# Queries and keys stored as high and low planes by the projections, and attention loops written with constants, in a two-layer streaming encoder step

## The chip, the core and the metric

The kernel runs on one core of a Trainium2 chip. The core has five engines with a queue of their own each: TensorE (PE; its weight loads are listed as PEld), VectorE (DVE), ScalarE (ACT), GpSimd (POOL) and SyncE (SP), which here issues every DMA. They wait for each other through semaphores. The time is the device time of one execution in microseconds (us). The kernel before takes 3953.59 us, the median of three runs (3952.23 to 3955.97).

## The reference

One step of an encoder with two layers, 1024 prompt frames and 8 running streams of 16 new frames over 2048 past ones, width 1024, everything in float32. What is computed, cut to what matters here:

```python
# layer 0: group A (sliding window, learned sinks) and group B (differential) side by side
qa, ka, va, qb, kb, vb = split(h @ w_in)          # rope on qa, ka, qb, kb
scores = einsum(q, k) * SCALE                     # SCALE = 64 ** -0.5
p = softmax(where(mask, scores, NEG_INF))         # A: with a sink; B: p0 - lam * p1
# layer 1: group C (forgetting attention, 16 heads, causal)
scores = einsum(q, k) * SCALE + cq - ck           # c = cumsum of the log forget values
o = einsum(softmax(scores), v)
# after each: x += rmsnorm(o @ w_out); x += rmsnorm(swiglu(rmsnorm(x)))
```

The keys, values and forget values of the new frames are outputs as well.

## The kernel before

A product of float32 numbers is made of three in a reduced float32 (`F32R`): a value is split into its rounded part (high) and the rest (low), and high x high, high x low and low x high are summed. For scores over 64 dimensions the high and the low part of the key stand above each other in one operand of 128 partitions (`k_both`), so that two products are enough.

The program is a row of stages with a barrier of all engines between them. Each owns its buffers:

- `abp` (`project_ab`): norm, the input projection of layer 0, rope; rows of keys and values go to the outputs, and queries and keys are turned (`tz`), copied (`cols`, L285) and stored in `qkt_ab` as columns of float32.
- `pa`, `pb` (`prompt_attention`): the prompt frames of group A (4 trips, two heads each) and of group B (4 trips, two halves of a head each).
- `sa` (`sample_window`), `sb` (`sample_attention`): the streams' frames of A and B; `sb` reads 8 units of 8 MB of cache.
- `abm` (merge), `f` (feed-forward), then `c` (`project_c`), which stores `qkt_c` and the decays `ck` and `neg_c8`; `pc` (prompt attention of C, 8 trips), `sc` (sample attention of C, 16 units), `cm`, `f`.

A trip of `prompt_attention` has 16 units: the 8 query tiles of the head e = 0, then those of e = 1, in the order 0, 2, 4, 6, 7, 5, 3, 1, so that in `pb` and `pc` tile t reads t + 1 key tiles (in `pa`, a window, at most 2). PE's order in a trip is written out: for each j, `score(j + 3)`, `turn(j + 1)` (the probabilities transposed) and `attend(j)` (times the values). Past unit 15 `score` goes on in the next trip: `score` of unit 16, which is the next trip's first, stands between `attend(12)` and `turn(14)`. DVE finds the maximum of each unit (L1045), scales and negates it (L1053, in `pa` L1050), copies half of the transposed groups and divides; ACT takes the exponential (L982) and copies the other half. ACT and DVE split queries and keys as they come from memory (`split_high` L971, `split_low` L1026 and L1030), in units 0 to 2 and 8 to 10 of a trip.

There are two buffers for queries and keys and two for values, one per e. The first `score` of a head, r = 0, waits for the splits of its queries and keys and for its values. SP's order in a trip i decides when they are fetched:

```python
            for i in range(trips - 1):
                for e in range(2):
                    sp.wait_ge(lo_split, 2 * (2 * i + e) + 2)
                    sp.wait_ge(hi_split, hi_steps * (2 * i + e + 1))
                    load_qk(i + 1, e)
                ...
                for e in range(2):
                    sp.wait_ge(pv_done, 4 + units * i + TILES_P * (e + 1))
                    load(i + 1, e)
                    store(i, e)
```

The raw buffers are free once split, so both `load_qk` of a trip go out early in it, and `load` (the values, L811) of e = 0 follows when unit 7 has been attended. The loops of `prompt_attention` on PE, ACT and DVE (`Fori`, all trips but the last) and those of `sample_attention` (all unit pairs but the first) are loops in the program, with addresses and waits from registers.

Of the kernel before, what the change touches and what calls it, by code (L numbers as in the profile page):

```python
# [25 lines left out]
P = 128  # L26
D = 1024
# [76 lines left out]
AB_ROWS = (KA, 0, VA, VA + 512)  # L104


def project_ab(nc, name, x_tile, gain, w, tables, qkt, v, k_rows_out, v_rows_out, direct):
# [9 lines left out]
    q_v = qkt.rearrange("(j p) n -> p j n", p=P)  # L117
    with Stage(nc, name) as st:
# [9 lines left out]
        cols = st.sb("cols", [P, 2, wide // P, P])  # L128
# [5 lines left out]
         whi_done, wlo_done, mm_done, z_done, cos_done, sin_done, rot_done, turned_done, cols_done) = (  # L134
# [3 lines left out]
                 "rot_done", "turned_done", "cols_done"))  # L138
# [19 lines left out]
        def key_stores(s):  # L158
            c, t = steps[s]
            return k_rows_out(c, t, zc[:, s % 2, 0:AB_TURNED[c]]) if s < roped else []  # L160

# [6 lines left out]
        def _(sp):  # L168
# [24 lines left out]
            for s, (c, t) in enumerate(steps):  # L193
# [11 lines left out]
                if 3 <= s < roped + 3:  # L205
                    r = s - 3
                    cr, tr = steps[r]
                    sp.wait_ge(cols_done, r + 1)
                    blocks = AB_TURNED[cr] // P
                    sp.dma_start(q_v[:, AB_ROWS[cr] // P:AB_ROWS[cr] // P + blocks, tr * P:(tr + 1) * P],  # L210
                                 cols[:, r % 2, 0:blocks]).then_inc(cols_stored[r % 2], 16)
# [5 lines left out]
            for s in (roped - 2, roped - 1):  # L217
                sp.wait_ge(k_stored[s % 2], stored_by(key_stores, s))
                sp.wait_ge(cols_stored[s % 2], 16 * (s // 2 + 1))
# [34 lines left out]
        def _(act):  # L254
# [25 lines left out]
            def columns_out(r):  # L280
                blocks = AB_TURNED[steps[r][0]] // P
                act.wait_ge(turned_done, r + 1)
                if r >= 2:
                    act.wait_ge(cols_stored[r % 2], 16 * (r // 2))
                act.activation(cols[:, r % 2, 0:blocks], tz[:, r % 2, 0:blocks], ACT.Copy).then_inc(cols_done, 1)  # L285

            for i in range(len(steps) + 4):
# [7 lines left out]
                if i >= 4:  # L295
# [3 lines left out]
                    if 3 <= s < roped + 3:  # L299
                        columns_out(s - 3)  # L300
# [4 lines left out]
        def _(dve):  # L305
# [18 lines left out]

            def rotate(s):
# [3 lines left out]
                if s >= 2:  # L329
                    dve.wait_ge(turned_done, s - 1)  # L330
# [9 lines left out]
            for i in range(1, len(steps) + 4):  # L340
# [9 lines left out]
                if i >= 4:  # L350
                    s = i - 4
                    c, t = steps[s]
                    if s < roped:
                        rotate(s)
                    for k in split_at(c, t):
# [3 lines left out]
        def _(pe):  # L359
# [25 lines left out]
            def turn(r):  # L385
                pe.wait_ge(rot_done, r + 1)
                if r >= 2:
                    pe.wait_ge(cols_done, r - 1)
                for j in range(AB_TURNED[steps[r][0]] // P):
# [2081 lines left out]
```

## Time and profile before

| | us |
|---|---|
| median of three runs | 3953.59 |
| profiled execution, its own time | 3951.05 |
| its span, first to last instruction | 3949.3 |
| PE busy in the span | 3560.1 (90%) |
| PE weight loads | 3116.8 (79%) |
| DVE busy | 1686.9 (43%) |
| ACT busy | 1248.5 (32%) |
| POOL busy | 257.6 (7%) |

The mean granted clock of TensorE is 0.954 of full speed. The stages follow each other at about these times: `abp` 0 to 277, `pa` to 404, `pb` to 580, `sa` to 636, `sb` to 845, `abm` to 985, `f` to 1870, `c` to 2203, `pc` to 2525, `sc` to 2945, `cm` to 3090, `f` to 3949. PE is the engine with most work everywhere but in `pa`, where DVE's busy time is the larger. A share of busy time says little across such stages: what a stage pays for is read from the waits inside it.

In the rows below a group of instructions names its line, engine, operation and tiles; a wait names who waited, for whom, the total, how often and the longest. A line number of a helper can serve several stages, and the tile's prefix (`pa_`, `pb_`, `pc_`, `sb_`, `sc_`) tells the stage.

### The profile page before, as it was taken

How to read it: one execution, taken by the hardware profiler on the slowest of the kernel's cores; microseconds unless marked ns; L12 is line 12 of the kernel's file. 1: busy time of each engine (PE TensorE's matmuls, PEld its weight loads, DVE VectorE, ACT ScalarE, POOL GpSimd, SP SyncE). 2: the span in 40 equal slices, each digit the busy share in tenths (PEclk: the TensorE clock that was granted, in tenths of full speed). 3: DMA queues.
4: the chain of work that ended last, by engine and by line, in shares of the span. 5: the costliest groups of instructions: out<-in, count | busy, mean ns of one | idle time of the engine just before them, and what ended most of it. 6: DMA issues, size and time to landing. Idle time of an engine off the chain costs nothing. (4 is left out here: it accounts for less than half of the span.)

```text
span 3949.3 us, 63233 instructions
## 1 busy us (share of the span) xinstructions
PE 3560.1 (90%) x23365; PEld 3116.8 (79%) x23365; DVE 1686.9 (43%) x3085; ACT 1248.5 (32%) x2296; POOL 257.6 (7%) x340
## 2 busy tenths in 40 slices
PE   8988776879899999996999799788879799999997
PEld 7867674657899999995899788655558799999997
DVE  4318773445333423336210488544434243333334
ACT  4226442443222121113221455445543212111111
POOL 2310000003100000004000000000002100000003
PEclk9997896989999999998999899899999899999999
DMA  4243425962311111112552434499973311111102
GB/s 157 85 120 88 100 68 198 374 222 100 89 40 42 34 51 42 32 43 92 145 158 80 105 86 107 158 345 348 348 257 143 94 36 49 42 32 53 42 21 102
DMA packets 379193, 466.99 MB, mean 118 GB/s; under 512 B 87136, under 2 KB 234352, under 8 KB 378544
## 3 DMA queue, kind: packets, MB, share of 16 engines
q1 hardware_dynamic: 379072, 465.39, 37.4%
q8 instruction: 75, 1.23, 0.1%
q14 instruction: 46, 0.38, 0.0%
HBM read 395.43 MB, written 70.80 MB: 118 GB/s over the span
## 5 line engine op out<-in xcount | busy, mean ns | idle before, releaser
L2171 DVE TENSOR_TENSOR f_gated<-f_gated,f_up 128x384 f32<-128x384 f32 x132 | 73.2, 554 | 739.9 <-ACT f_gated L2104 739.9
L2270 PE MATMUL f_gate<-m_ht_hi,f_w_hi 128*128 128x384 f32 x1056 | 354.6, 336 | 25.8 <-DVE f_w_lo L2163 25.8
L2195 DVE TENSOR_TENSOR f_y<-f_y,f_down 128x512 f32<-128x512 f32 x396 | 269.7, 687 | 229.3 <-PE f_down L2283 229.2
L2270 PE MATMUL f_gate<-m_ht_hi,f_w_lo 128*128 128x384 f32 x1056 | 354.2, 335 | 0.0
L2270 PE MATMUL f_gate<-m_ht_lo,f_w_hi 128*128 128x384 f32 x1056 | 354.2, 335 | 0.0
L2270 PE MATMUL f_up<-m_ht_hi,f_w_lo 128*128 128x384 f32 x1056 | 352.7, 334 | 0.0
L2270 PE MATMUL f_up<-m_ht_hi,f_w_hi 128*128 128x384 f32 x1056 | 352.7, 334 | 0.0
L2270 PE MATMUL f_up<-m_ht_lo,f_w_hi 128*128 128x384 f32 x1056 | 352.7, 334 | 0.0
L2283 PE MATMUL f_down<-f_wo_hi,f_act_hi 128*128 128x512 f32 x792 | 312.6, 395 | 10.6 <-DVE f_y L2195 9.2
L2283 PE MATMUL f_down<-f_wo_lo,f_act_hi 128*128 128x512 f32 x792 | 309.2, 390 | 0.0
L2283 PE MATMUL f_down<-f_wo_hi,f_act_lo 128*128 128x512 f32 x792 | 309.1, 390 | 0.0
L2104 ACT ACTIVATE f_gated<-f_gate 128x384 f32<-128x384 f32 x132 | 65.0, 493 | 684.5 <-PE f_up L2270 684.3
L2270 PEld LDWEIGHTS f_gate<-m_ht_hi,f_w_hi 128*128 128x128 f32 x1056 | 199.4, 189 | 27.4 <-issue 26.6
L2270 PEld LDWEIGHTS f_gate<-m_ht_lo,f_w_hi 128*128 128x128 f32 x1056 | 199.3, 189 | 0.8
L2270 PEld LDWEIGHTS f_gate<-m_ht_hi,f_w_lo 128*128 128x128 f32 x1056 | 199.2, 189 | 0.0
L2270 PEld LDWEIGHTS f_up<-m_ht_hi,f_w_lo 128*128 128x128 f32 x1056 | 198.2, 188 | 0.0
L2270 PEld LDWEIGHTS f_up<-m_ht_hi,f_w_hi 128*128 128x128 f32 x1056 | 198.2, 188 | 0.0
L2270 PEld LDWEIGHTS f_up<-m_ht_lo,f_w_hi 128*128 128x128 f32 x1056 | 198.2, 188 | 0.0
L2283 PEld LDWEIGHTS f_down<-f_wo_hi,f_act_hi 128*128 128x128 f32 x792 | 149.2, 188 | 52.6 <-DVE f_y L2195 18.9
L2283 PEld LDWEIGHTS f_down<-f_wo_hi,f_act_lo 128*128 128x128 f32 x792 | 148.9, 188 | 31.6
L2283 PEld LDWEIGHTS f_down<-f_wo_lo,f_act_hi 128*128 128x128 f32 x792 | 149.1, 188 | 29.4
L2113 ACT ACTIVATE f_wo_hi<-f_raw_o 128x2048 fp32r<-128x2048 f32 x22 | 42.2, 1919 | 405.2 <-PE f_down L2283 405.2
(393 smaller groups left out, 7354.3 us busy)
## 6 DMA issues: line engine op xcount, KB each, us to landing
sc_kc<-in_cache_c_k SPq DMA_DIRECT2D x64, 1024.0 KB, 14.6
sc_vc<-in_cache_c_v SPq DMA_DIRECT2D x64, 1024.0 KB, 10.1
f_raw<-in_w_ffn_in SPq DMA_DIRECT2D x88, 512.0 KB, 5.0
sb_kc<-in_cache_b_k SPq DMA_DIRECT2D x32, 1024.0 KB, 13.9
sb_vc<-in_cache_b_v SPq DMA_DIRECT2D x32, 1024.0 KB, 12.0
f_raw_o<-in_w_ffn_out SPq DMA_DIRECT2D x22, 1024.0 KB, 6.5
f_raw<-x SPq DMA_DIRECT2D x18, 512.0 KB, 4.1
abp_raw<-in_w_ab_in SPq DMA_DIRECT2D x32, 256.0 KB, 2.9
```

Source lines behind the costliest of these rows:

```text
L2104: act.activation(silu[:, b], gate[:, q, 0:gw], ACT.Silu).then_inc(silu_done, 1)
L2113: act.activation(wo_hi[:], raw_o[:], ACT.Copy).then_inc(ohi_done, 1)
L2171: dve.tensor_tensor(prod[:, b], silu[:, b], up[:, q, 0:gw], ALU.mult).then_inc(prod_done, 1)
L2195: dve.tensor_tensor(part, part, down[:, half, :], ALU.add).then_inc(added, 1)
L2270: last = pe.matmul(acc[:, q, 0:gw], a[:, s, k, u, :], b[:, k, token], start=(k == 0 and j == 0), stop=(k == KT - 1 and j == 2))
L2283: last = pe.matmul(down[:, half, :], a[:, s, t * P:(t + 1) * P], b[:, s, half * 512:(half + 1) * 512], start=(n == 0), stop=(n == 5))
```

## The change

The projections store queries (already scaled) and keys as two planes each, high and low, of the prompt frames only; the samples' queries go unsplit to a small tensor of their own. ACT's copy of the turned columns becomes the rounding copy, a new DVE operation makes the low plane, and SP stores two planes instead of one. The prompt attentions load the planes straight into the operands (six loads of 64 x 1024 and, in `pc`, one of the decays, instead of four and in `pc` six), so that the raw buffers, `split_high` and `split_low` go. What frees an operand's buffer is now the last score that reads it. The maximum is negated by its own instruction (`negate=True`), with no scale left to apply; in `pa` a minimum with the sink stays. In `sc` the decays are loaded as operands and ACT's copy of them goes. The `Fori` loops of the attentions become Python loops. In `c` a buffer of zeros shares the place of the past forget values and is cleared after they were turned.

```diff
 project_ab, new on DVE (and its like in project_c)
+            def columns_low(s):
+                r, blocks = turn_of[s], AB_TURNED[steps[s][0]] // P
+                dve.wait_ge(cols_done, r + 1)
+                if r >= 2:
+                    dve.wait_ge(cols_stored[r % 2], cols_stored_by(r - 2))
+                dve.scalar_tensor_tensor(out=cols_lo[:, r % 2, 0:blocks], in0=tz[:, r % 2, 0:blocks], scalar=scale_of(s),
+                                         in1=cols_hi[:, r % 2, 0:blocks].bitcast(F32), op0=ALU.mult,
+                                         op1=ALU.subtract).then_inc(colslo_done, 1)
...
 project_c
             make_identity(pool, ident, setup)
+            pool.wait_ge(past_turned, 4)
             pool.memset(zeros[:], 0.0).then_inc(zero_done, 1)
...
 prompt_attention, SP
             def load_qk(i, e):
-                for part in (slice(0, DH), slice(DH, P)):
-                    sp.dma_start(k_raw[part, e], qkt[bass.ds(k_rows(i, e), DH), 0:PROMPT]).then_inc(qk_loaded[e], 16)
-                    sp.dma_start(q_raw[part, e], qkt[bass.ds(q_rows(i, e), DH), 0:PROMPT]).then_inc(qk_loaded[e], 16)
-                if ck is not None:
-                    sp.dma_start(kc_raw[0:DH, e], qkt[bass.ds(k_rows(i, e), DH), 0:PROMPT]).then_inc(qk_loaded[e], 16)
-                    sp.dma_start(kc_raw[DH:DH + 2, e], ck[bass.ds(2 * i + e, 1)].rearrange(
+                k, q = bass.ds(k_rows(i, e), DH), bass.ds(q_rows(i, e), DH)
+                upper, lower = slice(0, DH), slice(DH, P)
+                sp.dma_start(k_both[upper, e].bitcast(F32), hi[k]).then_inc(qk_loaded[e], 16)
+                sp.dma_start(q_hi[upper, e].bitcast(F32), hi[q]).then_inc(qk_loaded[e], 16)
+                sp.dma_start(k_both[lower, e].bitcast(F32), lo[k]).then_inc(qk_loaded[e], 16)
+                sp.dma_start(q_hi[lower, e].bitcast(F32), hi[q]).then_inc(qk_loaded[e], 16)
+                sp.dma_start(q_lo[upper, e].bitcast(F32), lo[q]).then_inc(qk_loaded[e], 16)
+                if ck is None:
+                    sp.dma_start(q_lo[lower, e].bitcast(F32), lo[q]).then_inc(qk_loaded[e], 16)
+                else:
+                    sp.dma_start(k_hi[upper, e].bitcast(F32), hi[k]).then_inc(qk_loaded[e], 16)
+                    sp.dma_start(k_hi[DH:DH + 2, e].bitcast(F32), ck[bass.ds(2 * i + e, 1)].rearrange(
                         "h a n -> (h a) n")).then_inc(qk_loaded[e], 16)
...
             for i in range(trips - 1):
                 for e in range(2):
-                    sp.wait_ge(lo_split, 2 * (2 * i + e) + 2)
-                    sp.wait_ge(hi_split, hi_steps * (2 * i + e + 1))
+                    sp.wait_ge(scores_done, units * i + TILES_P * (e + 1))
                     load_qk(i + 1, e)
...
 PE, in score()
                 if r == 0:
-                    pe.wait_ge(lo_split, 2 * (2 * i + e) + 2)
-                    pe.wait_ge(hi_split, hi_steps * (2 * i + e + 1))
+                    pe.wait_ge(qk_loaded[e], 16 * n_qk_loads * (i + 1))
                     pe.wait_ge(loaded[e], 16 * n_loads * i + 16 * n_loads)
...
-            with pe.Fori(0, trips - 1) as i:
+            for i in range(trips - 1):
                 trip(i, True)
...
 DVE, in maximum()
-                dve.tensor_reduce(top[:, j % 4:j % 4 + 1], scores[:, j % 2, 0:count[t] * P], AX.X,
-                                  ALU.max).then_inc(top_done, 1)
+                if sinks is None:
+                    dve.tensor_reduce(neg_top[:, j % 4:j % 4 + 1], scores[:, j % 2, 0:count[t] * P], AX.X, ALU.max,
+                                      negate=True).then_inc(neg_done, 1)
+                    return
...
 sample_attention, ACT
-                if not diff:
-                    act.wait_ge(bias_loaded[k], 32 * i + 32)
-                    act.wait_ge(s_done, SG * u + SG)
-                    act.activation(bias[:], bias_raw[:, k], ACT.Copy).then_inc(bias_done, 1)
```

On SP, in the middle of `pc`, this is one trip of the kernel before (the wait for the splits stands ahead of each L803 that begins a batch, the wait for an attended head ahead of each L811, the wait for the outputs ahead of L825):

```order
L803 DMA pc_k_raw<-qkt_c 64x1024
L804 DMA pc_q_raw<-qkt_c 64x1024
L803 DMA pc_k_raw<-qkt_c 64x1024
L804 DMA pc_q_raw<-qkt_c 64x1024
L806 DMA pc_kc_raw<-qkt_c 64x1024
L807 DMA pc_kc_raw<-ck 2x1024
L811 DMA pc_v<-v_c 128x8x64
L825 DMA o_c<-pc_out 128x8x64
L811 DMA pc_v<-v_c 128x8x64
L825 DMA o_c<-pc_out 128x8x64
```

And this is the same place of the changed kernel, from the batch for e = 1 on (the wait for the trip's sixteenth score stands ahead of L885):

```order
L885 DMA pc_k_both<-hi_c 64x1024
L886 DMA pc_q_hi<-hi_c 64x1024
L887 DMA pc_k_both<-lo_c 64x1024
L888 DMA pc_q_hi<-hi_c 64x1024
L889 DMA pc_q_lo<-lo_c 64x1024
L893 DMA pc_k_hi<-hi_c 64x1024
L894 DMA pc_k_hi<-ck 2x1024
L898 DMA pc_v<-v_c 128x8x64
L908 DMA o_c<-pc_out 128x8x64
L898 DMA pc_v<-v_c 128x8x64
L908 DMA o_c<-pc_out 128x8x64
```

The order of the batches is the same; what has moved is the point in the trip at which the batch for e = 1, and with it all that is queued behind it, may start.

On DVE, in unit 1 of a trip of `pc`, the kernel before has these rows (maximum and its negation, a copy of turned probabilities, the division, the first split of the other head's keys; `ISA` and `REGISTER_ALU` serve the loop's registers):

```order
L1045 TENSOR_REDUCE pc_top<-pc_scores 128x1
L1053 TENSOR_SCALAR pc_neg_top<-pc_top 128x1
L950 ISA
L956 COPY pc_probs_t<-pc_turned 128x512
L1066 REGISTER_ALU
L1067 RECIPROCAL pc_inv<-pc_total 128x1
L1068 REGISTER_ALU
L1081 TENSOR_SCALAR pc_out<-pc_pv,pc_inv 128x64
L1024 ISA
L1026 TENSOR_TENSOR pc_k_both<-pc_k_raw,pc_k_both 64x1024
```

The changed kernel has there, over two units:

```order
L1100 TENSOR_REDUCE pc_neg_top<-pc_scores 128x1
L1033 COPY pc_probs_t<-pc_turned 128x512
L1121 RECIPROCAL pc_inv<-pc_total 128x1
L1135 TENSOR_SCALAR pc_out<-pc_pv,pc_inv 128x64
L1100 TENSOR_REDUCE pc_neg_top<-pc_scores 128x1
L1033 COPY pc_probs_t<-pc_turned 128x512
L1121 RECIPROCAL pc_inv<-pc_total 128x1
L1135 TENSOR_SCALAR pc_out<-pc_pv,pc_inv 128x64
```

The negation, the splits and the register work have left DVE's row; the operations between them are the same. PE's own order of products does not change in the attentions.

## Rows read from the trace of the kernel before

**Rows 1.** Busy time by stretch: `pa`, `pb`, `pc` from first score, and all of `c`.
```profile
core 0: us, PE busy (x) PEld busy (x) DVE busy (x) ACT busy (x) POOL busy (x), PEclk, DMA share, GB/s
287.60:402.00 114.40, 92.90 (x552) 82.56 (x552) 97.73 (x375) 68.76 (x238) 0.00 (x0) 0.78 0.41 92
415.90:572.80 156.90, 141.88 (x1087) 125.87 (x1088) 135.17 (x338) 83.82 (x189) 0.00 (x0) 0.98 0.31 76
2213.40:2520.50 307.10, 288.18 (x2235) 257.53 (x2235) 251.57 (x635) 183.47 (x398) 0.00 (x0) 0.99 0.39 88
...
1870.00:2203.00 333.00, 316.30 (x1754) 296.70 (x1752) 54.91 (x83) 74.15 (x149) 3.67 (x9) 0.97 0.40 120
```

**Rows 2.** Waits of PE, 287.5 to 402: us in total, times, longest us.
```profile
PE pa_scores L903 <- ACT pa_probs L982: 10.0, 22, 0.8
PE pa_pv L926 <- DVE pa_probs_t L956: 8.5, 7, 1.2
```

**Rows 3.** Waits of PE, 415.5 to 573.
```profile
PE pb_turned L916 <- DVE pb_probs_t L956: 13.2, 17, 1.4
```

**Rows 4.** Waits of PE, 2213 to 2521.
```profile
PE pc_scores L903 <- DVE pc_q_lo L1030: 16.4, 1, 16.4
PE pc_turned L916 <- DVE pc_probs_t L956: 16.3, 22, 0.9
```

**Rows 5.** Splits on DVE in `pa`: duration ns min/median/max, first and last start us.
```profile
L1026 DVE TENSOR_TENSOR pa_k_both<-pa_k_raw,pa_k_both x8: 1222/1222/1222, 285.1 to 380.0; 64x1024 fp32r<-64x1024 f32 x8
L1030 DVE TENSOR_TENSOR pa_q_lo<-pa_q_raw,pa_q_hi x8: 1215/1215/1225, 286.4 to 382.4; 128x1024 fp32r<-128x1024 f32 x8
```

**Rows 6.** Timeline of SP's queue in `pc`: start us, duration us, line, DMA issued.
```profile
2228.09 0.44 SPq L803 DMA_DIRECT2D pc_k_raw<-qkt_c  x1
...
2231.13 0.44 SPq L807 DMA_DIRECT2D pc_kc_raw<-ck  x1
2237.09 0.40 SPq L811 DMA_DIRECT2D pc_v<-v_c  x1
```

**Rows 7.** DMA of two microseconds of the same stretch (last two columns: share, GB/s).
```profile
2229.00:2230.00 1.00, 0.96 (x9) 0.78 (x9) 0.96 (x4) 0.67 (x2) 0.00 (x0) 1.00 0.61 143
...
2235.00:2236.00 1.00, 1.00 (x10) 0.96 (x9) 0.66 (x4) 0.83 (x2) 0.00 (x0) 1.00 0.11 21
```

**Rows 8.** The tile `pc_v`: loads of values, from issue to landing.
```profile
DMA to landing us min/median/max: 2.8/2.9/10.5
```

**Rows 9.** Timeline of PE in `pc`: last score of a trip, next trip's first.
```profile
2248.33 0.23 PE L906 MATMUL pc_scores<-pc_mask,pc_ident_b 128*128 128x128 bf16 x1
...
2251.02 0.31 PE L903 MATMUL pc_scores<-pc_k_both,pc_q_hi 128*128 128x128 f32 x1
```

**Rows 10.** The same in `pb`.
```profile
451.56 0.23 PE L906 MATMUL pb_scores<-pb_mask,pb_ident_b 128*128 128x128 bf16 x1
...
454.72 0.30 PE L903 MATMUL pb_scores<-pb_k_both,pb_q_hi 128*128 128x128 f32 x1
```

**Rows 11.** The same in `pa`.
```profile
325.96 0.28 PE L906 MATMUL pa_scores<-pa_mask,pa_ident_b 128*128 128x256 bf16 x1
...
328.16 0.31 PE L903 MATMUL pa_scores<-pa_k_both,pa_q_hi 128*128 128x128 f32 x1
```

**Rows 12.** Granted clock (third column from the right) in `sb` around an idle PE.
```profile
663.00:664.00 1.00, 0.00 (x0) 0.00 (x0) 0.09 (x1) 0.88 (x1) 0.00 (x0) 0.60 1.04 383
...
673.00:674.00 1.00, 1.00 (x9) 1.00 (x8) 0.64 (x1) 0.29 (x1) 0.00 (x0) 0.78 1.05 385
```

**Rows 13.** Timeline of PE in `sb`: transposes after that idle time, and later ones.
```profile
668.38 6.16 PE L1286 MATMUL sb_k_ps<-sb_ident,sb_kc 128*128 128x128 f32 x32 [8.51 <-DMA sb_kc<-in_cache_b_k]
...
694.05 2.62 PE L1286 MATMUL sb_k_ps<-sb_ident,sb_kc 128*128 128x128 f32 x20 [0.32 <-DVE sb_kt L1404]
```

**Rows 14.** Timeline of PE in `sb` near the loop's first return.
```profile
738.27 0.58 PE L1359 MATMUL sb_o_ps<-sb_vn,sb_probs_t 16*32 16x128 f32 x2 [2.39 <-issue]
```

**Rows 15.** Waits of DVE in `pc`, 2203 to 2525.
```profile
DVE pc_top L1045 <- issue: 1.3, 6, 0.2
```

**Rows 16.** The clearing of the zeros in `c`.
```profile
L541 POOL MEMSET c_zeros<- x1: 1818/1818/1818, 1873.1 to 1873.1; 128x2064 f32 x1
```

More of the change, by code:

```diff
@@ L116, in project_ab @@
     w_v = w.rearrange("(k p) n -> p k n", p=P)
-    q_v = qkt.rearrange("(j p) n -> p j n", p=P)
+    hi_v, lo_v, sample_v = (ap.rearrange("(j p) n -> p j n", p=P) for ap in (q_hi, q_lo, q_sample))
+    turns = [s for s in range(roped) if not (AB_PIECES[steps[s][0]][0] in AB_KEYS and steps[s][1] == TILES_P)]
+    turn_of = {s: r for r, s in enumerate(turns)}
+    split_turns = [s for s in turns if steps[s][1] < TILES_P]
     with Stage(nc, name) as st:
@@ L420, in project_c @@
     row_steps = sum(kind != "q" for _, kind, _ in steps)
-    key_steps = [s for s, x in enumerate(steps) if x[1] == "k"]
+    key_steps = [s for s, x in enumerate(steps) if x[1] == "k" and x[2] < TILES_P]
     col_steps = key_steps + [s for s, x in enumerate(steps) if x[1] == "q"]
@@ L576, in _ @@
                 if kind == "q":
[L577 removed]
+                    columns_high(s)
                 else:
@@ L815, in load @@
                     sp.dma_start(sink[:, e:e + 1], rows(s_i)).then_inc(loaded[e], 16)
-            def copy_rows(i):
-                for dst, src in copies(i) if copies is not None else []:
-                    sp.dma_start(dst, src).then_inc(rows_copied, 16)
             def store(i, e):
@@ L992, in trip @@
                     ahead(copy_odd, i, j + 1, more)
-                    if j < hi_steps:
-                        split_high(i, 1, j)
-                    elif TILES_P <= j < TILES_P + hi_steps and more:
-                        split_high(i + 1, 0, j - TILES_P)
-            for step in range(hi_steps):
-                split_high(0, 0, step)
             exponential(0, 0)
@@ L1002, in _ @@
             copy_odd(0, 0)
-            with act.Fori(0, trips - 1) as i:
+            for i in range(trips - 1):
                 trip(i, True)
@@ L1100, in _ @@
             copy_even(0, 0)
-            with dve.Fori(0, trips - 1) as i:
+            for i in range(trips - 1):
                 trip(i, True)
@@ L1202, in each_unit @@
             step(0, 1, False)
-            with eng.Fori(1, trips) as i:
+            for i in range(1, trips):
                 step(i, 0, False)
@@ L1247, in load_v @@
                         "b (t p) c -> p (b t) c", p=P)).then_inc(v_loaded[parts * k + x], 16)
-            with sp.Fori(0, trips) as i:
+            for i in range(trips):
                 for k in range(2):
```

291 lines of the change are left out of this document (162 added, 129 removed).

## Prediction

> **What bounds the kernel now.** I first cut the span into stages by busy time, then read PE's waits stage by stage, then SP's queue, since the change touches what DVE and ACT do for PE and when SP may issue. In `pb` and `pc` PE is busy 141.88 of 156.9 us and 288.18 of 307.1 us, at a clock of 0.98 and 0.99; there PE sets the pace [rows 1]. In `pa` DVE is the fuller engine (97.73 of 114.4 us against PE's 92.9), at a mean PE clock of 0.78 [rows 1]. Inside the stages PE waits for little: 10.0 + 8.5 = 18.5 us in `pa` [rows 2], 13.2 us in `pb` [rows 3], 16.3 us in `pc` [rows 4], nearly all for DVE and ACT to copy or make probabilities. That is all that lighter DVE and ACT queues can give back. PE never waits for a load inside a stage, though each trip fetches new queries, keys and values. The question is whether this stays so.
>
> **Part 1: the splits and the negation go.** In `pa` DVE loses 8 x 1.222 + 8 x 1.215 = 19.5 us [rows 5], of a stage in which PE waited 18.5 us; `pb` loses as many splits, `pc` twice as many, both the negation as well. A fuller share of DVE is gone than the waits were long, so most of the waits should go: I take 15 of 18.5 us in `pa`, 12 of 13.2 in `pb`, 14 of 16.3 in `pc`, together **-41**. Bounds: nothing, if the waits come from the length of the chain score, maximum, exponential, copy and not from the load of DVE; -48 if all go. The register work of the loops is not in it.
>
> **Part 2: the values of e = 0 come late.** This decides. Before, both batches of queries and keys leave early in a trip, and the values of e = 0 after unit 7: in the trip shown the batch for e = 1 is issued at 2228.09 and the values' load at 2237.09, some 14 us ahead of the score that needs it at 2251.02 [rows 6, 9]. Now the batch for e = 1 waits for the trip's last score, unit 15, because the operand itself is the buffer. The load of values for e = 0 is queued on SP behind that batch, and PE's very next score, unit 16, waits for those values. Queued behind that score on PE are the transposes of unit 14 and all later work, and ACT and DVE have nothing to do once they have finished unit 15.
>
> How late: SP needs 0.44 us and more for an issue, the six of a batch took 2231.13 + 0.44 - 2228.09 = 3.5 us [rows 6]. The data starts to move about 1.2 us after the first issue and ends at about 2235.1; the seven one-microsecond slices whose first and last are shown carry 1.34 MB, five loads of 256 KB and 8 KB, at some 229 GB/s [rows 7]. The new batch is six loads of 256 KB and 8 KB, the values 256 KB more: 1.84 MB, at 229 GB/s 8.0 us. With the 1.2 us at the start and about 0.5 us at the end for the landing and SP's own start, the values are there 9.7 us after unit 15's score. (The issue of eight, 4.6 us, is the shorter of the two.) A load of values by itself lands in 2.8 us [rows 8], of which 1.1 are its bytes at that rate, so the fixed part is 1.7, as used.
>
> The cover is what PE still has to do between the two scores: 2251.02 - 2248.56 = 2.5 us in `pc` [rows 9], 2.9 in `pb` [rows 10], 1.9 in `pa` [rows 11], where a faster pace makes it about 1.7. The stall of a trip's end is then 9.7 - 2.5 = 7.2 us in `pc`, seven times: 50.4. In `pb` the values are 512 KB (1.1 us more): 10.9 - 2.9 = 8.0, three times: 24.0. In `pa` the sink's small load follows (0.3 more): 10.0 - 1.7 = 8.3, three times: 24.9. Together **+99**. Bounds: at a rate a fifth lower, which I set as an estimate with no row for it, the bytes take 2 us longer, +26; at a rate a quarter higher, the busiest slices being above their mean, 1.7 us less each, -22; nothing at all if the values landed within the cover. I keep the middle, the rate that was measured on the same kind of batch.
>
> The page "DMA: Bandwidth & Descriptors" of the Trainium skill (section "Anatomy of one DMA", for another issue path) puts a DMA at 2.0 us plus its bytes over 436 GB/s. By that the values would be there after 6.2 us and the sum of stalls would be 13 x 3.5 = 46 us smaller. The slices of this trace stand against it, and the sum goes by them.
>
> **Part 3: the clock after each stall.** In `sb` PE stood idle for 8.51 us; the granted clock fell to half (1.2 GHz of 2.4) 3.7 us into it and came back 5 us after work began again [rows 12, 13]. Its first 32 transposes took 6.16 us, while 20 later ones took 2.62, so 32 take 4.19: 2.0 us lost [rows 13]. An idle time of 7 to 8 us should cost the same: 10 x 2.0 in `pb` and `pc`, and in `pa`, where the clock falls anyway, 3 x 1: **+23**. Bounds 0 and 10 x 2.5 + 3 x 2.5 = 33.
>
> **Part 4: loops with constants.** At each of the six returns of `pc`'s loop DVE shows 0.2 us of issue, 1.3 in all [rows 15]; it is not on PE's path. On PE one gap of 2.39 us stands near the first return in `sb` [rows 14], and one like it in `sc`. I let both go: **-4.9**; bounds 0, and below as a rival, plus 2.4 per unit.
>
> **Part 5: the rest.** In the projections ACT's copies stay one each, DVE gets some 72 new operations of under 1 us beside a PE that is busy 316.3 of 333 us in `c`, where DVE has 54.91 us of work and the DMA engines are at 0.40 [rows 1]: hidden. If that cover were gone a projection's step would wait for one such operation each, 40 us in `c` at the most; nothing points there. SP issues one store more a step, 0.4 to 0.6 us against steps of 4 to 6 us. The last step of `c` is not covered: one more DVE operation and two more issues ahead of the final store, 0.6 + 2 x 0.44 = **+1.5**. The clearing of zeros (1.818 us, at 1873.1 today [rows 16]) must now wait for the last transposes of the past, and DVE's scan waits for it; DVE has two steps of PE of room, so 0, at most one step, 6. The first score of each prompt attention waits for more bytes and no splits (in `pc` the end of the entry's wait is a split [rows 4]): 0, between -3 and +2 each. In `sc` ACT loses a copy a unit that PE does not wait for: 0. Samples' queries, the scales and the minimum in `pa`: 0.
>
> **Sum.** -41 + 99 + 23 - 4.9 + 1.5 = +78 on the profiled execution's 3951.05 (span 3949.3): 4029. The runs' median is 2.5 above it, so 4031.5; I predict **4031**.
>
> **Rivals.**
> A, the other side: the values are not late, because PE's work between the two scores covers them. Then part 2 and 3 are nothing and 3951.05 + 2.5 - 41 - 4.9 + 1.5 = 3909. For it: no load is waited for today. Against it: 2.5 us of cover against a load that by itself takes 2.8 and now has 1.58 MB in front. It decides from a landing of 2.5 us down. 5%.
> B, short stalls: the engines move the batch a quarter faster (-22) and the clock does not fall for 5 to 6 us of idle time (-23): 3986 to 4009. 12%.
> C, code in a straight line is fetched late: the gap of 2.4 us comes once in each of the 22 units of `sb` and `sc` that were in loops, when the DMA engines are full: 4031 + 4.9 + 53 = 4089. For it: the gap of [rows 14] is there. Against it: it comes once in a stage. 7%.
> D, the change doesn't do what it says: the waits of part 1 belong to the chain, the lighter DVE gives 15 us and not 41: 4057. 10%.
> E: the branches. The Trainium skill ("Runtime: NRT & Kernel Launch", section "Instruction fetch mechanics") says that a taken branch breaks sequential prefetch and stalls, so that unrolling is preferred. The mechanism here would be a gap of 2.4 us on PE at each of 18 returns (2, 2 and 6 in the prompt attentions, 2 and 6 in the samples'), 43 us to win and 38 more than I count: 3993. The trace shows two such gaps and 0.2 us on DVE, so 1%.
>
> **How the numbers follow.** Forecast 65%, its own range 4010 to 4056 (the rate of the loads and the clock). A 5, B 12, C 7, D 10, E 1%. The range takes in most of B and D and the forecast: 3990 to 4062. Everything but A is slower by over 0.2% (8 us, about what three runs of this kernel can tell from no change): slower 0.94, faster 0.05, same 0.01.
>
> **What would show it.** In the changed profile PE should have a wait of 7 to 8 us for a DMA of values, on the first score of a trip, 7 times in `pc`, 3 in `pb`, 3 in `pa`, nothing else of that size; a granted clock of half for some 5 us after each; the waits for `pc_probs_t` near zero; no split. SP's queue should show the values' load issued about 4 us after a trip's last score. A median under 3960 would prove part 2 wrong; waits for instruction issue in the samples' units would prove C.

## The result, and the profile after

The changed kernel takes **4038.6 us** (median of four runs, 4036.5 to 4039.6) against 3954.4 for the kernel before on the same chip: a ratio of 1.0214, 95% interval 1.0201 to 1.0227. The forecast was 4031, its range 3990 to 4062. The profiled execution took 4037.7 us, its span 4035.9, against 3951.1 and 3949.3: 86.6 us more in the span. The forecast for that execution was +78.

In this table a stage runs from PE's first to PE's last launch of its own matmuls (scores in the prompt attentions, transposes into `sb_k_ps` and `sc_k_ps` in the samples'). It is the yardstick of everything that follows. The last row is the kernel of the first experiment.

| span, stages in us | span | `pa` | `pb` | `sb` | `pc` | `sc` |
|---|---|---|---|---|---|---|
| before | 3949.3 | 108.2 | 154.7 | 195.8 | 302.1 | 411.8 |
| after | 4035.9 | 116.7 | 168.2 | 189.1 | 377.9 | 402.9 |
| difference | +86.6 | +8.5 | +13.5 | -6.7 | +75.8 | -8.9 |
| values first | 3864.2 | 83.1 | 135.6 | 188.9 | 273.6 | 403.5 |

What lies between the stages adds up to +4.4. The loss is in `pc`, and the two stages that the change hardly touches became shorter.

PE's waits of the changed kernel come first: line and tile, what released it, us in total, times, longest.

```profile
PE pc_scores L980 <- issue: 57.6, 7, 8.4
PE pa_scores L980 <- issue: 29.4, 3, 9.9
PE pb_scores L980 <- issue: 26.3, 3, 9.0
...
PE pa_scores L980 <- ACT pa_probs L1052: 1.9, 9, 0.4
...
PE pb_turned L993 <- DVE pb_probs_t L1033: 0.8, 4, 0.2
...
PE pa_pv L1003 <- DVE pa_probs_t L1033: 0.3, 1, 0.3
```

Seven, three and three waits: one at each trip's end, 113.3 us together, where before had none. The waits of [rows 2] have shrunk to 1.9 and 0.3 us, that of [rows 3] to 0.8, and the one for `pc_probs_t` is gone. The profile names "issue" as the releaser, not a load. SP's queue shows which load it is (start us, duration us, line, what is issued).

```profile
2266.31 0.45 SPq L885 DMA_DIRECT2D pc_k_both<-hi_c  x1
...
2270.00 0.44 SPq L894 DMA_DIRECT2D pc_k_hi<-ck  x1
2270.49 0.39 SPq L898 DMA_DIRECT2D pc_v<-v_c  x1
```

PE's timeline of the same microseconds (the same columns; in brackets the idle time before).

```profile
2266.05 0.23 PE L983 MATMUL pc_scores<-pc_mask,pc_ident_b 128*128 128x128 bf16 x1
...
2266.78 1.90 PE L1003 MATMUL pc_pv<-pc_v,pc_probs_t 128*128 128x64 f32 x16
2277.00 0.45 PE L980 MATMUL pc_scores<-pc_k_both,pc_q_hi 128*128 128x128 f32 x1 [8.33 <-issue]
```

The last score of the trip ends at 2266.28. The batch follows it at once, the values' load stands eighth, and PE's next score starts 10.7 us later, after 2.4 us of other work. In [rows 6] the same load was issued 14 us ahead of its use. The trace also has the landing of this load: 6.42 us after its issue, at 2276.91, 0.09 us ahead of the score. In all thirteen stalls the score starts 0.09 us after such a landing, in `pc` and `pb` that of the values, in `pa` that of the sink's load right behind them. So "issue" stands here for a wait for these loads.

The clock, in slices of two microseconds around this stall and then around one in `pb` (columns as in [rows 1]; the granted clock is third from the right).

```profile
2268.00:2270.00 2.00, 0.67 (x7) 0.53 (x5) 0.28 (x1) 0.00 (x0) 0.00 (x0) 1.00 0.97 244
2270.00:2272.00 2.00, 0.00 (x0) 0.00 (x0) 0.00 (x0) 0.00 (x0) 0.00 (x0) 1.00 1.03 223
2272.00:2274.00 2.00, 0.00 (x0) 0.00 (x0) 0.00 (x0) 0.00 (x0) 0.00 (x0) 0.68 1.04 223
2274.00:2276.00 2.00, 0.00 (x0) 0.00 (x0) 0.00 (x0) 0.00 (x0) 0.00 (x0) 0.50 1.18 184
...
2286.00:2288.00 2.00, 2.00 (x8) 1.50 (x8) 0.83 (x4) 0.89 (x2) 0.00 (x0) 0.50 0.09 22
2288.00:2290.00 2.00, 2.00 (x9) 1.82 (x9) 1.44 (x3) 1.21 (x2) 0.00 (x0) 0.55 1.06 240
2290.00:2292.00 2.00, 2.00 (x16) 1.67 (x16) 1.43 (x2) 0.82 (x4) 0.00 (x0) 1.00 0.00 0
...
462.00:464.00 2.00, 0.00 (x0) 0.00 (x0) 0.00 (x0) 0.00 (x0) 0.00 (x0) 0.91 1.03 231
...
470.00:472.00 2.00, 2.00 (x17) 1.84 (x17) 0.84 (x3) 0.30 (x1) 0.00 (x0) 0.88 0.00 0
472.00:474.00 2.00, 2.00 (x17) 1.86 (x17) 1.70 (x5) 0.75 (x3) 0.00 (x0) 1.00 0.00 0
```

A slice at 0.68 holds (1 - 0.68) x 2 x 2 = 1.3 us of half clock. So in `pc` the clock falls at 2272.7 and is back at 2289.8: half for 17 us, of which 12.8 are work. The slices at half show 8 to 12 matmuls, those at full 16 and more. In `pb` the fall is at 463.6, the score at 467.2, the return at 470.5: only 3.3 us of work at half clock. The other stalls are like these two: 12.8 to 15.7 us of work at half clock in each of `pc`'s seven, 3.3, 5.8 and 3.5 in `pb`'s three. The fall itself came between 1.3 and 5.0 us into the idle time. I had counted one price for both.

The same three stages whole, of the kernel after:

```profile
287.40:404.10 116.70, 83.18 (x530) 71.70 (x531) 75.12 (x340) 53.86 (x216) 0.00 (x0) 0.79 0.57 122
424.80:593.00 168.20, 140.71 (x1067) 128.10 (x1067) 104.21 (x255) 70.11 (x172) 0.00 (x0) 0.90 0.41 95
2233.50:2611.40 377.90, 320.22 (x2187) 290.61 (x2188) 191.22 (x469) 140.66 (x348) 0.00 (x0) 0.81 0.39 84
```

DVE's work in `pc` is down to 191.2 us (251.6 in [rows 1], whose windows are a few us longer), and PE is busy for longer with the same matmuls at a clock of 0.81. The lighter DVE did what it could; the clock ate it.

### The profile page after: what moved, and what is told of

It is laid out like the page before. It is cut to its first block and busy times, and to the rows that moved or that the text cites. A ratio compares the mean times of both kernels' runs of the same rounds, so it can differ in the third digit from the quotient of the medians.

```text
span 4035.9 us, 59973 instructions
## 1 busy us (share of the span) xinstructions
PE 3580.6 (89%) x23352; PEld 3142.4 (78%) x23352; DVE 1607.6 (40%) x2877; ACT 1144.6 (28%) x2204; POOL 257.0 (6%) x340
## 5 line engine op out<-in xcount | busy, mean ns | idle before, releaser
L2327 PE MATMUL f_down<-f_wo_hi,f_act_hi 128*128 128x512 f32 x792 | 313.2, 395 | 10.7 <-DVE f_y L2239 9.4
L2327 PEld LDWEIGHTS f_down<-f_wo_hi,f_act_hi 128*128 128x128 f32 x792 | 149.5, 189 | 52.8 <-DVE f_y L2239 19.1
L1336 PE MATMUL sc_k_ps<-sc_ident,sc_kc 128*128 128x128 f32 x1024 | 136.9, 284 | 28.6 <-DMA sc_kc<-in_cache_c_k 20.6
```

The lines of the kernel that those rows point to most:

```text
L1336: last = pe.transpose(k_ps[:, r % 3, t * P:(t + 1) * P], kc[:, x, t, j * P:(j + 1) * P], ident[:])
L2327: last = pe.matmul(down[:, half, :], a[:, s, t * P:(t + 1) * P], b[:, s, half * 512:(half + 1) * 512], start=(n == 0), stop=(n == 5))
```

## The experiments

Theory 1 is the prediction's: the changed kernel loses its time because the values of e = 0 come after the batch for e = 1 (stalls), and because TensorE's clock falls in each stall. Its rivals, told with their numbers in the expectations, leave a large part of the loss in place when the values come early. Every kernel is timed against the kernel before on its own chip; a difference under some 5 us between kernels of different groups is within their intervals.

**Values first.** SP's loop waits for each head's scores and values in turn, instead of both batches first.

```diff
                 for e in range(2):
                     sp.wait_ge(scores_done, units * i + TILES_P * (e + 1))
                     load_qk(i + 1, e)
-                for e in range(2):
                     sp.wait_ge(pv_done, 4 + units * i + TILES_P * (e + 1))
                     load(i + 1, e)
                     store(i, e)
```

> The changed kernel with one thing moved on SP: the values and the output store of a head follow directly behind that head's batch of queries and keys, so that nothing is queued ahead of the values of e = 0 when the trip's last score ends. If the late values are the cause (theory 1), the 13 waits of 8 to 9 us on a trip's first score (113 us) go, and in pc PE's busy time falls from 325 back to about 288 us because the granted clock no longer falls: 4038.6 - 113 - 37 = 3889, or up to 3900 as some waits for copies come back. If the longer busy time in pc has another cause, the unrolled code or the operands that come straight from memory (theory 2), only the waits go: 3925. If the waits have nothing to do with the values (theory 3): no change, 4038.

Measured: **3866.4 us**, ratio to before 0.9785 (0.9769 to 0.9802). Its three prompt stages (columns as in [rows 1]), and then the largest that are left of PE's waits inside them:

```profile
285.70:368.80 83.10, 76.77 (x530) 63.27 (x531) 73.95 (x340) 53.75 (x216) 0.00 (x0) 0.96 0.83 173
389.20:524.80 135.60, 134.35 (x1067) 122.26 (x1067) 103.61 (x255) 70.32 (x172) 0.00 (x0) 0.98 0.49 118
2165.20:2438.80 273.60, 273.53 (x2187) 249.52 (x2187) 190.34 (x468) 141.59 (x348) 0.00 (x0) 0.99 0.54 115
```

```profile
PE pa_scores L979 <- ACT pa_probs L1051: 2.6, 13, 0.4
...
PE pb_turned L992 <- DVE pb_probs_t L1032: 0.8, 4, 0.2
PE pa_scores L979 <- issue: 0.6, 1, 0.6
```

In `pc` PE is busy 273.5 of 273.6 us. One line taken out is worth 172 us, and this version beats both kernels: 2.2% under before. Theory 1 holds. Yet it had expected 3889. PE's busy time fell by 46.7 us in `pc`, where 37 were expected, and by 6.4 in `pa` and in `pb`, where nothing was. In `pc` it now lies 9.7 us below that of the kernel before, so the rest of the change is worth more than I had counted.

**Values first in `pc` alone.** The same loop under `if causal`; `pa` and `pb` keep the changed order.

> The same move in the prompt attention of layer 1 (pc) alone, pa and pb as in the changed kernel. Theory 1: pc loses 7 waits (58 us) and 37 us of PE at half clock, 4038.6 - 95 = 3944, with pa and pb unchanged (29 and 26 us of waits). Theory 2: 4038.6 - 58 = 3981.

Measured: 3934.1 us, ratio 0.9952 (0.9935 to 0.9969). `pc` takes 273.5 us; `pa` and `pb` keep their waits (28.9 and 25.9 us, three times each) and their 116.3 and 168.7 us. So the cost is a matter of each stage by itself: 104 us of it in `pc`, 68 in the two others.

**The late batch put into the kernel before.** There the splits stay; one wait makes the batch for e leave only after that head's last score, as in the changed kernel.

```diff
                     sp.wait_ge(hi_split, hi_steps * (2 * i + e + 1))
+                    sp.wait_ge(scores_done, units * i + TILES_P * (e + 1))
                     load_qk(i + 1, e)
```

> The kernel before with the wait for the head's last score added ahead of each batch of queries and keys, splits and loops as before: the late fetch alone. The batches are one (pc) and two (pa, pb) loads smaller, so the stalls should be 6.1 us in pc, 5.7 in pb and 5.8 in pa by the rate of 229 GB/s, about 1 us more each by what the changed kernel showed: 77 to 90 us, and the clock in pc 7 x 5 = 37. Theory 1: 3953.6 + 77 to 90 + 37 = 4068 to 4080, less some 10 us of waits that the stalls swallow. Theory 2: 4030 to 4040, with the full clock in pc. Theory 3: 3954.

Measured: 4087.0 us, ratio 1.0341 (1.0324 to 1.0359), from one added line, and above the 4068 to 4080 expected. Here the profile names the load:

```profile
PE pc_scores L904 <- DMA pc_v<-v_c: 47.2, 7, 7.0
PE pb_scores L904 <- DMA pb_v<-v_ab: 19.1, 3, 7.3
PE pa_scores L904 <- DMA pa_sink<-in_a_sinks: 19.0, 3, 6.5
```

The waits sum to 85.3 us; the execution is 135.6 longer. `pc` alone grew from 302.1 to 391.0: 47.2 of waits, and 43.6 more of busy PE (283.2 to 326.8), where the expectation had 37. In `pb` and `pa`, for which it had no clock at all, PE's busy time grew by 6.3 and 2.3. It is the clock that was sized too small, and neither the planes nor the written-out loops are to blame for it.

**The values' load at other places in the batch.** Three kernels on the changed one: the load of e = 0's values with three loads of the batch ahead of it, with two, and ahead of the whole batch. All still wait for the trip's last score.

```diff
+                sp.wait_ge(pv_done, 4 + units * i + TILES_P)
+                sp.wait_ge(scores_done, units * i + 2 * TILES_P)
+                load(i + 1, 0)
+                load_qk(i + 1, 1)
```

(This is the third of them; the others put `load` behind three and behind two of the issues in `load_qk`.)

> The changed kernel, with the load of values of e = 0 issued behind the third load of the batch for e = 1 and not behind the last. If the queue ahead sets the stall, three loads of 256 KB less are 0.79 MB or 3.4 us less: stalls of 4.8 us in pc, 5.4 in pb and pa, together 13 x 3.4 = 44 us less. The clock fell 3.7 us into an idle time, so it may still fall: 4038.6 - 44 = 3994 if it does and stays low as long, 3957 if it doesn't fall. If the stall is a fixed cost of a landing and not the queue, no change: 4038.

> As the run before, but with the values of e = 0 as third in the batch for e = 1 (two loads ahead). One load less ahead than in the middle of the batch: stalls of some 4.0 us in pc instead of 5.1 (a load of 256 KB at 229 GB/s is 1.1 us), 58 to 62 us in all instead of 74. If the clock still falls each time, PE busy in pc stays near 320 us and the time is 3980 to 3988; if four microseconds are the edge below which it doesn't fall (it fell 3.6 to 3.7 us into an idle time in the traces so far), PE busy drops to 288 and the time to 3935 to 3950.

> The changed kernel (4038.6 us) with one load moved: the values of e = 0 are issued right ahead of the batch for e = 1, still after the trip's last score (the place in the middle, three loads behind the head of the batch, gave 3998.0 and stalls of 5.1 us in pc). If a load shares the engines only with what is ahead of it: it lands in the 2.8 us of one alone, 0.3 to 0.6 us after PE's cover of 2.5: stalls under 1 us in pc, under 2 in pb and pa, and no fall of the clock: 3875 to 3890. If the seven loads behind it take part of the engines while it runs: stalls of 1.5 to 3 us, 20 to 40 us in all, 3895 to 3915. Whether the clock falls after so short an idle time decides some 35 us more in pc alone.

| loads ahead | time, us | waits `pa`, `pb`, `pc` | `pc` | PE busy in `pc` |
|---|---|---|---|---|
| 7 (changed kernel) | 4038.6 | 29.4, 26.3, 57.6 | 377.9 | 320.2 |
| 3 | 3998.0 | 20.8, 17.5, 36.0 | 354.9 | 318.8 |
| 2 | 3985.4 | 18.6, 15.3, 28.6 | 345.8 | 317.2 |
| 0 | 3923.5 | 9.1, 7.1, 7.7 | 301.3 | 290.5 |
| 0, not waiting for e = 1's scores | 3866.4 | 0.6, 0, 0 | 273.6 | 273.5 |

The stalls follow the queue: 1.1 us less in each of `pc`'s seven for one load fewer (36.0 to 28.6), 3.1 for four, one of which is the 8 KB of the decays (57.6 to 36.0). The clock doesn't follow them: between 8.2 and 4.1 us of mean wait PE's busy time hardly moves, so the edge at four microseconds that I had put up fell (3985 measured, 3935 to 3950 expected). The kernel with nothing ahead lands at 3923, above the 3895 to 3915 of its longer stalls, by the clock that this expectation had left open, though its waits are short. One of them on PE's timeline, and then the slices around it:

```profile
2304.28 0.30 PE L983 MATMUL pc_scores<-pc_k_both,pc_q_hi 128*128 128x128 f32 x1 [1.55 <-issue]
```

```profile
2304.00:2306.00 2.00, 1.72 (x15) 1.75 (x16) 1.04 (x3) 0.46 (x2) 0.00 (x0) 0.91 1.01 223
2306.00:2308.00 2.00, 2.00 (x10) 1.69 (x10) 0.29 (x2) 0.00 (x0) 0.00 (x0) 0.50 1.05 227
...
2314.00:2316.00 2.00, 2.00 (x10) 1.81 (x9) 1.44 (x3) 1.16 (x2) 0.00 (x0) 0.53 0.98 220
2316.00:2318.00 2.00, 2.00 (x17) 1.67 (x16) 1.36 (x2) 0.81 (x4) 0.00 (x0) 1.00 0.05 13
```

An idle time of 1.55 us, at full clock throughout; the clock falls at 2305.6, when PE is at work again, and stays at half for 10 us. A fall follows the waits of 1.05 and 1.21 us too (10 and 14 us at half), and none those of 0.85, 0.98, 0.98 and 1.13. Over the stage, three falls go with 17.0 us of busy time (290.5 against 273.5), so a wait of some 1 us costs either itself or nearly 6 more.

**Where the other 40 us come from.** Values first gains 86 us on before, where the prediction had -41 for splits and negation and -4.9 for loops. Each of the next kernels puts one part back into the kernel with values first (3866.4 us). The stand-ins for the splits have the shapes and places of before's:

```diff
+            def split_high(i, e, step):
+                part = slice(0, P if step < 2 else DH + 2)
+                act.wait_ge(lo_split, max(0, 2 * (2 * i + e)))
+                act.activation(split_up[part, step], split_in[part, step % 2], ACT.Copy).then_inc(hi_split, 1)
...
+                dve.tensor_tensor(split_down[part, step], split_in[part, step], split_up[part, step].bitcast(F32),
+                                  ALU.subtract).then_inc(lo_split, 1)
```

> The same kernel (3866.4 us) with stand-ins for the splits: at the places where before had them, ACT makes two copies a head (three in pc, the third on 66 partitions) and DVE two subtractions a head (64 and 128 partitions, in pc 64 and 64), all of 1024 columns, on tiles that nothing else uses, so that the work is there and no load or score waits for it. If the load of DVE and ACT is what PE waited for: pa +15 to +25, pb +10 to +15, pc +14 to +25, together 3905 to 3925. If the splits cost nothing by their load and only by what waited for them: 3866 to 3872. In between the stages tell: pa, where DVE is the fuller engine, should show most.

Measured: 3914.1 us, ratio 0.9907 (0.9891 to 0.9922): +48. `pa` +22.4, `pb` +9.2, `pc` +13.3 us, the last two just below what was expected. PE's waits, and then the whole of `pa`:

```profile
PE pa_scores L984 <- ACT pa_probs L1056: 10.2, 25, 0.7
PE pa_pv L1007 <- DVE pa_probs_t L1037: 8.5, 7, 1.4
PE pc_turned L997 <- DVE pc_probs_t L1037: 8.5, 15, 0.6
PE pb_turned L997 <- DVE pb_probs_t L1037: 7.2, 11, 1.1
```

```profile
287.30:392.80 105.50, 86.58 (x530) 76.01 (x531) 92.24 (x355) 66.23 (x230) 0.00 (x0) 0.82 0.65 137
```

The waits of [rows 2] are back (10.2 and 8.5, against 10.0 and 8.5), and half of those of [rows 3, 4]: it was the load of DVE and ACT that PE waited for. And in `pa` PE's clock is 0.82 where it was 0.96, its busy time 86.6 where it was 76.8. Of the 22.4 us, 9.8 are this longer busy time.

The negation as an operation of its own:

```diff
-                    dve.tensor_reduce(neg_top[:, j % 4:j % 4 + 1], scores[:, j % 2, 0:count[t] * P], AX.X, ALU.max,
-                                      negate=True).then_inc(neg_done, 1)
+                    dve.tensor_reduce(top[:, j % 4:j % 4 + 1], scores[:, j % 2, 0:count[t] * P], AX.X,
+                                      ALU.max).then_inc(top_done, 1)
+                    dve.wait_ge(top_done, n + 1)
+                    dve.tensor_scalar(neg_top[:, j % 4:j % 4 + 1], top[:, j % 4:j % 4 + 1], -1.0, None,
+                                      ALU.mult).then_inc(neg_done, 1)
```

> The same kernel (3866.4 us) with the maximum and its negation as two operations on DVE again in pb and pc (the reduction to one column, then a multiplication of that column by -1 behind a wait): 64 + 128 = 192 units with one more small operation of about 0.1 us and one more hand-over. If the chain score, maximum, exponential sets PE's waits, each unit is later by 0.1 to 0.2 us where PE waits at all: +10 to +25, 3876 to 3891. If only the load of DVE counts (192 x 0.1 us beside PE that is busier than DVE): nothing to +3, 3866 to 3869.

Measured: 3879.8 us, ratio 0.9818 (0.9805 to 0.9832): +13, `pb` +5.8, `pc` +6.7. The chain's length counts, at the low end of what was expected of it. The waits are `pb_turned` 4.4 us in 8 times and `pc_turned` 3.3 in 15.

The loops with a register, in the prompt attentions on PE, ACT and DVE, and in the sample attentions on all engines:

```diff
-            for i in range(trips - 1):
+            with pe.Fori(0, trips - 1) as i:
                 trip(i, True)
```

> The same kernel (3866.4 us) with the three prompt attentions' loops on PE, ACT and DVE over a register again; SP's loop stays written out. The three stages got 72 us shorter than before (25, 19 and 28), where I had counted 41 for the work taken off DVE and ACT and nothing for the loops. Theory L: a return costs each engine issue time at which PE then waits, some 1 to 3 us at each of the 3 + 3 + 7 trip ends: 3880 to 3900. Theory M: the loops cost only what the trace of before showed on PE in these stages, nothing: 3866 to 3868, and all 72 us belong to splits and negation.

> The kernel with each head's values loaded right behind its queries (3866.4 us), and the two sample attentions' loops with a register again on all engines (the first two units and SP's first trip stand ahead of the loop). In that kernel the two stages take 163.3 and 376.7 us against 170.5 and 384.6 before: 15 us shorter, where I had counted 4.9 for loops. Theory L (the loops are all of it: registers that must be computed for each trip's addresses and wait values hold the engines' issue back): 3881, with sb and sc near 170 and 384. Theory M (the loops cost the one gap of 2.4 us in each stage, and the rest came from the negation on DVE and the bias copy on ACT, which each stood between a unit's last score and its exponential): 3871. The returns of the loops cost nothing: 3866.

Measured: 3871.0 (0.9800, 0.9786 to 0.9813) and 3869.6 (0.9795, 0.9781 to 0.9808). In the first `pa` grew by 2.8 us and `sb`, whose code is the same, by 4.1; in the second `sb` and `sc` grew by 1 each. Neither time can be told from that of values first within the intervals, and neither is theory L's 15 to 30 us.

Two more, for the sample stages: negation and bias copy put back, and then these and the loops together, so that the code of `sb` and `sc` is the one of before.

> The kernel with each head's values behind its queries (3866.4 us), and in the two sample attentions the negation as an operation of its own on DVE (8 + 16 units) and in sc the copy of the forget bias on ACT (16 units, 1.7 us each by the busy time that ACT loses there, 27 us) again; loops stay written out. The two stages were 7 and 8 us shorter than before, of which the loops gave 1 + 1. If negation and copy are the rest: sb near 195 us from its first transpose to its last against 188.9, sc near 411 against 403.5, 3878 to 3880. If they are covered (the DMA engines are at 0.97 and 0.98 in these stages, so the caches' loads set the pace): 3866 to 3869, and the rest of the 15 us lies in the loads themselves (351 against 339 GB/s, 338 against 329).

> The kernel with each head's values behind its queries (3866.4 us), and both sample attentions as they stood before, loops over a register on all engines, negation and bias copy together; only the samples' queries come from their own store. One at a time, the loops cost 3 us (3869.6) and negation with copy 2 (3868.4), while the two stages had become 15 us shorter (from their first transposes to their last 195.8 to 188.9 and 411.8 to 403.5). If the edits cover for each other, so that only all together reach the time that the caches' loads leave free: sb near 195, sc near 411, 3880 to 3884. If the sample code has nothing to do with it and the shorter stages come from what the loads find (where their rows lie, or what ran before): sb near 189, sc near 404, 3870 to 3873.

Measured: 3868.4 (0.9788, 0.9774 to 0.9801) and 3870.3 (0.9796, 0.9783 to 0.9810). With before's sample code `sb` takes 190.9 us and `sc` 407.6, against 195.8 and 411.8 before and 188.9 and 403.5 without it. So of the 15 us that these stages won, the code of the samples explains at most 6, and perhaps less: the nine kernels with the sample code of values first, the changed kernel among them, spread from 187.9 to 193.0 us in `sb` and from 401.6 to 407.7 in `sc`, one profiled execution each.

Of the other 9, 7.6 are busy time of PE (164.3 against 160.2 us in `sb`, 360.7 against 357.2 in `sc`). In the kernel before the clock falls at the end of the wait for issue of [rows 14], and again at its twin of 2.5 us in `sc`. These are the slices of two microseconds around the first (columns as in [rows 1]):

```profile
738.00:740.00 2.00, 1.06 (x4) 0.32 (x3) 0.48 (x2) 0.00 (x0) 0.00 (x0) 0.57 1.05 386
740.00:742.00 2.00, 2.00 (x10) 2.00 (x11) 1.38 (x5) 0.00 (x0) 0.00 (x0) 0.50 1.00 338
742.00:744.00 2.00, 2.00 (x11) 2.00 (x10) 0.76 (x2) 0.89 (x2) 0.00 (x0) 0.50 1.06 324
744.00:746.00 2.00, 2.00 (x15) 1.95 (x13) 0.90 (x2) 0.87 (x2) 0.00 (x0) 0.72 1.06 389
```

Both falls last 6.8 us, with some 6.2 us of work, which at full clock would be about 3 us shorter. The last kernel has neither these two falls nor the gaps; its waits for issue in these stages are short:

```profile
PE abm_turned L1883 <- issue: 2.4, 1, 2.4
PE sc_k_ps L1333 <- issue: 1.5, 6, 0.3
...
PE sb_k_ps L1333 <- issue: 0.5, 2, 0.3
```

So the 9 us go with two gaps and the clock behind them. That is read from traces and not shown, since no run adds or takes out such a gap alone. The loops are the same as before, so the gap is not the loop's. Nor does the samples' code set its place: the kernel with the prompt loops put back has the sample code of values first, and there a gap stands in `sb`, with 6.9 us of half clock behind it, in the profile in which `sb` takes 193.0 us.

```profile
PE sb_o_ps L1408 <- issue: 2.2, 1, 2.2
```

Values first has one of 2.1 in `sc`, with no fall behind it. What makes such a gap is open.

## Why the prediction was right, and where it was not

**Part 2, the late values: right in mechanism, 14 us short.** 13 stalls at the places named, 8.2, 8.8 and 9.8 us on average instead of 7.2, 8.0 and 8.3: 113.3 instead of 99. The cover was 2.4 us, as taken. The term that missed is the 9.7 us from last score to values: it took 10.7. The engines began to move in the slice from 2268 on and were at work until about 2277, at 223 to 244 GB/s at first and then 184 and 146 in the last slices; 229 for all bytes was too even. The Trainium skill ("DMA: Bandwidth & Descriptors", section "Anatomy of one DMA") has 2.0 us plus the bytes over 436 GB/s for one DMA on another issue path. An estimate from these figures, with the batch taken as one DMA, would have the values there after 6.2 us, and the stalls some 13 x 4.5 = 58 us shorter than measured. The placement series stands against it too: a load of 256 KB fewer ahead took (36.0 - 28.6) / 7 = 1.1 us off each of `pc`'s stalls, which is some 250 GB/s.

**Part 3, the clock: this is the step that failed.** I took 2.0 us for each stall of `pb` and `pc`, from one case in `sb` [rows 12, 13], and 1 in `pa`: 14 in `pc`, 6 in `pb`, 3 in `pa`, 23 in all, at most 33. Against the kernel with values first, which has the same work and no stall, PE's busy time is longer by 320.2 - 273.5 = 46.7 us in `pc`, 6.4 in `pb`, 6.4 in `pa`: 59.5. In `pb` 2.1 us per stall, as taken; in `pa` 2.1 where 1 was taken; in `pc` 6.7, because there the clock stayed at half for 12.8 to 15.7 us of work. What a fall costs is about half of the work done at half clock: 99 us of such work in `pc`'s seven stalls went with 46.7, 12.6 us in `pb`'s three with 6.4, and 34 us in the three falls of `pc` with nothing ahead of the values with 17.0. (In `pa` 21.7 us went with 6.4.) By its own reading of `sb` the prediction had 5 us of such work per stall. The size was carried over from a row of another stage with other work, and even its upper bound was too low. It also read the fall in `sb` as 3.7 us into the idle time; the slice at 0.60 [rows 12] puts it at 663.2, 3.3 us in. Nothing in the sum hangs on that, but the expectations that follow took it for an edge, and in the changed kernel the fall came after 1.3 to 5.0 us.

**Part 1, splits and negation: the waits right, the worth of a wait wrong.** From before to values first the listed waits fell by 14.9 us in `pa`, 13.4 in `pb`, 16.5 in `pc` (15, 12 and 14 forecast). The stages fell by 25.1, 19.1 and 28.5. Most of the difference is PE's busy time: 89.5 to 76.8, 139.7 to 134.4, 283.2 to 273.5. In `pa` that is the clock, 0.78 before and 0.96 now, which came back when the many short waits went. In `pb` and `pc` the granted clock is the same in both (0.98, 0.99), and a matmul takes the same mean time (`pc_pv` 269 ns, the scores of 512 columns 479 and 480). What changed is how much of their time they overlap: in `pc` the durations of all matmuls sum to 631.9 us before and 630.7 now, and of these 348.8 and 357.1 are overlap. PE stood idle there 62 times before, counting the shortest gaps, and 9 times now. I read it so that behind a wait the next matmul starts into an empty engine; the ends of matmuls are modelled in the profile, so this reading is argued and not shown. So this term was -72.7, the prompt loops included, and not -41, outside its bound of -48, which held the waits alone. Put back singly, the splits make 44.9 of it in the stages' lengths, the negation 12.8 and the loops 2.8 at most; the other 12 us show in no single kernel, and whether they belong to the parts together was not run.

**Part 4, the loops: the reason was wrong.** The gaps that I charged to them are there without them and gone with them. What the loops cost by themselves is 3 to 5 us in each of two kernels, which is not told from nothing; that it is near the 4.9 is chance. The sample stages gave 15 us. At most 6 go with their code; the rest goes with the two gaps, which I had priced at their length alone, without the fall of the clock behind each.

**Part 5.** From the end of `sb` to the first score of `pc` the changed kernel takes 3.4 us more (1.5 forecast). The entries of the prompt stages wait 16.7, 16.8 and 16.6 us for sink and values, where before they waited 15.3 to 16.4 for a split: within the 2 us given.

**The sum.** Costs forecast at +122 came to +172, gains forecast at -44 came to -86. Both errors are over 40 us, with opposite signs, and 4031 stood next to 4038.6 thanks to that. With the gains alone put right the forecast would have been some 3990.

**The rivals.** A (values covered, 3909) fell: the stalls are there. It says what the kernel would be without them, and that is 3866, not 3909. B (short stalls, no fall of the clock) fell: the stalls were longer and the clock falls even after a wait of 1.05 us. C fell: the written-out loops bring no gap per unit. D fell: the lighter DVE gave all the waits that I had counted on. E fell: the Trainium skill ("Runtime: NRT & Kernel Launch", section "Instruction fetch mechanics") has a taken branch stall the engine where its target lies outside what is fetched ahead; here the 10 returns of the prompt loops, put back, cost at most 5 us in all, not 2.4 us each. Of what was to be seen, a wait "for a DMA of values" came as a wait for issue, which by name alone would have spoken for C; the queue and the landings told them apart. The granted clock was at half for 12.8 to 15.7 us of work in `pc`, not for 5.

## What to carry to other kernels

When a buffer becomes an operand, its reload can start only after the last use. Look at what else stands behind that reload in the same queue: here it was one load with an earlier use, and moving it ahead of the wait turned +2.1% into -2.2%. A wait of TensorE that recurs should be priced by what the engine does afterwards in the same stage, and not only by its length: in `pc` 8.2 us of waiting cost 15 and 1 us cost up to 7. And when a forecast has a gain and a loss, test each alone, since the total may agree for the wrong reasons.

## What the runs showed of the hardware

- The work done at half clock after a stall differs by stage: 3.3 to 5.8 us in `pb`'s three stalls, 12.8 to 15.7 in `pc`'s seven, in stalls of almost equal length (8.6 to 9.0 and 8.0 to 8.4 us). What makes the difference is open; no run varied it.
- The clock also fell 1.4 us after PE had gone back to work, behind an idle time of 1.55 us at full clock.
- Short waits cost more than their length at an unchanged clock: with the negation back in `pc`, the stage grew by 6.7 us while its idle time grew by 4.6, and PE's busy time by 2.1 (273.5 to 275.6) for the same matmuls.
- A load ahead of seven others is not a load by itself: the seven loads of values issued ahead of the batch in `pc` landed after 3.1 to 3.8 us, those of before, with no batch behind them, after 2.8 to 3.0 (the smallest and the median are in [rows 8]). The slowest, issued at 2300.41, landed at 2304.19, and the score started at 2304.28.
